# Experts of a mixture layer: gate, up and down matrices streamed as whole rows through a ring of one matrix

### Which function is being tuned?

```
D_MODEL, SEQ, N_EXPERTS, TOP_K, D_FF_EXPERT = 1024, 256, 8, 2, 3584

def moe_swiglu(h, router_w, w_gate, w_up, w_down):
    ...
    logits = (h @ router_w).astype(jnp.float32)
    top_val, top_idx = lax.top_k(logits, TOP_K)
    wts = jax.nn.softmax(top_val, axis=-1)
    gate = jnp.sum(jax.nn.one_hot(top_idx, N_EXPERTS, dtype=jnp.float32) * wts[..., None], axis=-2)
    def run(args):
        xc, gc = args
        a = jnp.einsum('nd,edf->nef', xc, w_gate)
        u = jnp.einsum('nd,edf->nef', xc, w_up)
        hid = jax.nn.silu(a) * u * gc[..., None].astype(xc.dtype)
        return jnp.einsum('nef,efd->nd', hid, w_down)
    ...
```

### What was edited?

Gate, then up, then down of an expert are each taken whole. A unit of gate or up is now one of the eight row slices k: every partition reads one full row of 3584 columns, 14 KB in one piece (1.75 MB a unit, 8 units a matrix). Before, a partition read pieces of 4 KB, and of 2 KB in the last step. A unit of down is 4 rows of 1024 per partition, 16 KB in one piece (2 MB a unit, 7 units), where it was 8 KB. The ring holds exactly one matrix (14.7 MB, as many bytes as before), and each load waits for the last unit under it of the matrix before. The whole gate of three token groups stands in six PSUM banks: banks 0 to 2 with 4 x 512 columns, banks 3 to 5 with 4 x 384; the up product then goes into the same banks, each once its silu has been read. Matmuls of gate and up have 512 or 384 columns instead of 256; those of down keep 256, and y is accumulated in banks 6, 7 and 0 over the whole matrix, so that it is copied once instead of added up three times. The store of y is issued behind up unit 0, the load of the next token rows behind up unit 2. The raw and split buffers of the earlier layers are laid out so that the ring overlaps them, and the reduction that finds the largest count of tokens of an expert moves ahead of the gather.

```diff
-STEPS = 4
-WIDE = 1024
+ROUNDS = ((0, 512), (2048, 384))
 LANES = 32
 GROUPS = 3
+ROWS = len(ROUNDS) * GROUPS
...
-PER_EXPERT = 42
-RING = 14
+DOWN_UNIT = 4
+DOWN_CHUNKS = D_E // P
+DOWN_UNITS = DOWN_CHUNKS // DOWN_UNIT
+COUNTED = 2 * (KC - 1) + DOWN_UNITS
...
-            deep = mb("deep", [P, RING - RAW, UNIT])
+            ring = mb("ring", [P, KC * D_E])
...
-            e_silu = mb("e_silu", [P, GROUPS, 256])
-            e_hid = mb("e_hid", [P, GROUPS, 256])
-            eT = mb("eT", [P, STEPS, GROUPS, KC, LANES])
+            e_hid = mb("e_hid", [P, GROUPS * D_E // 4])
+            eT = mb("eT", [P, DOWN_CHUNKS, CAPACITY])
...
-        def ring(k):
-
-            n = k % RING
-            if n < RAW:
-                return raw[:, (MOE_U + n) % RAW, :]
-            m = n - RAW
-            if m < 2 * SPLIT:
-                m = (MOE_U + m // 2) % SPLIT + SPLIT * (m % 2)
-            return deep[:, m, :]
+        def row(b):
+
+            col, n = ROUNDS[b // GROUPS]
+            at = GROUPS * col // 4 + (b % GROUPS) * n
+            return col, n, at, b % GROUPS
+
+        def gate_up_unit(k):
+            return ring[:, k * D_E:(k + 1) * D_E]
+
+        def down_unit(q):
+            return ring[:, q * DOWN_UNIT * D:(q + 1) * DOWN_UNIT * D]
+
+        def under(size_above, k, size):
+
+            return ((k + 1) * size - 1) // size_above
...
-        GATE, UP = 0, 3
-        down_at = ((6, 0), (7, 0), (5, 256))
-        down_end = (20, 32, 42)
+        down_banks = (6, 7, 0)
...
-            def load_ring(k, src, i, half):
-
-                first = isinstance(i, int) and i == 0
-                if not first or half or k >= RING:
-                    sp.wait_ge(ring_used, i * PER_EXPERT + (MOE_UNITS * half + k - RING + 1))
-                elif k < RAW:
-                    sp.wait_ge(lo_ready, MOE_U + k - RAW + 1)
+            def load_gate(k, src, i, half):
+
+                if isinstance(i, int) and i == 0 and not half:
+                    need = under(UNIT, k, D_E)
+                    sp.wait_ge(lo_ready, MOE_U - RAW + min(need + 1, RAW))
+                    if need >= RAW:
+                        sp.wait_ge(unit_used, MOE_U - SPLIT + min((need - RAW) // 2 + 1, SPLIT))
                 else:
-                    sp.wait_ge(unit_used, MOE_U - SPLIT + min((k - RAW) // 2 + 1, SPLIT))
-                sp.dma_start(ring(k).rearrange("p (a b) -> p a b", a=src.shape[1]), src).then_inc(ring_landed[k % RING], 16)
+                    sp.wait_ge(ring_used, i * COUNTED + (COUNTED * (EXPERTS * half - 1) + 2 * (KC - 1) + under(DOWN_UNIT * D, k, D_E) + 1))
+                sp.dma_start(gate_up_unit(k), src).then_inc(gate_landed[k], 16)
+
+            def load_up(k, src, i, half):
+
+                if k < KC - 1:
+                    sp.wait_ge(ring_used, i * COUNTED + (COUNTED * EXPERTS * half + k + 1))
+                else:
+                    sp.wait_ge(gate_done, i * ROWS + ROWS * (EXPERTS * half + 1))
+                sp.dma_start(gate_up_unit(k), src).then_inc(up_landed[k], 16)
+
+            def load_down(q, src, i, half):
+
+                k = under(D_E, q, DOWN_UNIT * D)
+                if k < KC - 1:
+                    sp.wait_ge(ring_used, i * COUNTED + (COUNTED * EXPERTS * half + KC - 1 + k + 1))
+                else:
+                    sp.wait_ge(up_done, i * ROWS + ROWS * (EXPERTS * half + 1))
+                sp.dma_start(down_unit(q).rearrange("p (m n) -> p m n", n=D), src).then_inc(down_landed[q], 16)
...
-                k = 0
-                for j in range(STEPS + 1):
-                    if j < STEPS - 1:
-                        for w in (eg, eu):
-                            for hf in range(4):
-                                load_ring(k, w[:, 2 * hf:2 * hf + 2, WIDE * j:WIDE * j + WIDE], i, half)
-                                k += 1
-                    elif j < STEPS:
-                        for hf in range(2):
-                            for w in (eg, eu):
-                                load_ring(k, w[:, 4 * hf:4 * hf + 4, WIDE * j:D_E], i, half)
-                                k += 1
-                    if j:
-                        chunks = KC if j < STEPS else KC // 2
-                        ed = moe_w_down[0, bass.ds(i, 1), WIDE * (j - 1):WIDE * (j - 1) + chunks * P, :].rearrange("a (p m) n -> p (a m) n", m=chunks)
-                        for hf in range(chunks // 2):
-                            load_ring(k, ed[:, 2 * hf:2 * hf + 2, :], i, half)
-                            k += 1
-                            if k == 18 and not first:
-                                store_y(i - 1, half)
-                            if k == 20 and not last:
-                                sp.wait_ge(x_stored, 64 * (half + 1))
-                                sp.wait_ge(sel_ready, i + (EXPERTS * half + 1))
-                                for t in range(4):
-                                    sp.dma_start(x_rows[LANES * t:LANES * t + LANES, :, :],
-                                                 x_sent[bass.ds(i * CAPACITY + CAPACITY, CAPACITY), LANE_COLS * t:LANE_COLS * t + LANE_COLS]
-                                                 .rearrange("(g s) c -> s g c", g=GROUPS)).then_inc(x_rows_landed, 16)
+                for k in range(KC):
+                    load_gate(k, eg[:, k, :], i, half)
+                for k in range(KC):
+                    load_up(k, eu[:, k, :], i, half)
+                    if k == 0 and not first:
+                        store_y(i - 1, half)
+                    if k == 2 and not last:
+                        sp.wait_ge(x_stored, 64 * (half + 1))
+                        sp.wait_ge(sel_ready, i + (EXPERTS * half + 1))
+                        for t in range(4):
+                            sp.dma_start(x_rows[LANES * t:LANES * t + LANES, :, :],
+                                         x_sent[bass.ds(i * CAPACITY + CAPACITY, CAPACITY), LANE_COLS * t:LANE_COLS * t + LANE_COLS]
+                                         .rearrange("(g s) c -> s g c", g=GROUPS)).then_inc(x_rows_landed, 16)
+                q = 0
+                for col, n in ROUNDS:
+                    chunks = 4 * n // P
+                    ed = moe_w_down[0, bass.ds(i, 1), col:col + 4 * n, :].rearrange("a (p m) n -> p (a m) n", m=chunks)
+                    for part in range(chunks // DOWN_UNIT):
+                        load_down(q, ed[:, DOWN_UNIT * part:DOWN_UNIT * (part + 1), :], i, half)
+                        q += 1
...
+                    for b in range(ROWS):
+                        col, n, at, g = row(b)
+                        act.wait_ge(gate_done, i * ROWS + (ROWS * EXPERTS * half + b + 1))
+                        nc.scalar.activation(e_hid[:, at:at + n], psum[:, b, 0:n], ACT.Silu).then_inc(e_silu_ready, 1)
...
+                def hidden(i, b):
+                    col, n, at, g = row(b)
+                    done = ROWS * EXPERTS * half + b + 1
+                    dve.wait_ge(up_done, i * ROWS + done)
+                    V.tensor_tensor(e_hid[:, at:at + n], e_hid[:, at:at + n], psum[:, b, 0:n], ALU.mult).then_inc(e_hid_ready, 1)
+                    dve.wait_ge(e_hid_ready, i * ROWS + done)
+                    m, chunks = 4 * col // (4 * P), 4 * n // P
+                    V.transpose(eT[:, m:m + chunks, LANES * g:LANES * g + LANES],
+                                e_hid[:, at:at + n].rearrange("p (a m) -> p m a", m=chunks)).then_inc(eT_ready, 1)
+
+                def copy_y(i):
+
+                    dve.wait_ge(ring_used, i * COUNTED + COUNTED * (EXPERTS * half + 1))
+                    if not isinstance(i, int) or i:
+                        dve.wait_ge(y_stored, i * 64 + 64 * (EXPERTS - 1) * half)
+                    elif half:
+                        dve.wait_ge(scatter_done, 4 * half)
+                    V.tensor_copy(y_e[:, 2, :], psum[:, down_banks[2], 0:256])
+                    V.tensor_copy(y_e[:, 0:2, :], psum[:, 6:8, 0:256]).then_inc(y_added, 1)
...
-                def landed_at(i, k):
-
-                    pe.wait_ge(ring_landed[k % RING], i * (16 * PER_EXPERT // RING) + 16 * ((u0 + k) // RING + 1))
-
-                def project(i, k, bank):
-
-                    for hf in range(4):
-                        landed_at(i, k + hf)
-                        w = ring(k + hf).rearrange("p (a b) -> p a b", a=2)
-                        for g in range(GROUPS):
-                            for c in range(2):
-                                kk = 2 * hf + c
+                def project(i, landed, k, order, before_row, done):
+
+                    pe.wait_ge(landed[k], i * 16 + 16 * (e0 + 1))
+                    w = gate_up_unit(k)
+                    for b in order:
+                        col, n, at, g = row(b)
+                        before_row(b)
+                        for t in range(4):
+                            last = M.matmul(psum[LANES * t:LANES * t + LANES, b, 0:n], sel[:, k, LANES * g:LANES * g + LANES],
```

(177 more changed lines are left out.)

21 lines of the change are left out of this document (removed).

### What does the profiler show before the change?

The page is one execution under the profiler, slowest core; times in us unless marked ns, Lnnn a source line. Parts: engine busy times, 40 slices in busy tenths (PEclk is TensorE's granted clock), DMA queues, the critical chain, the costliest instruction groups (busy, mean ns, idle before and its releaser), DMA issues.

```text
span 1523.8 us, 43086 instructions
## 1 busy us (share of the span) xinstructions
PE 1468.8 (96%) x20432; PEld 1094.0 (72%) x20432; DVE 465.7 (31%) x490; ACT 336.7 (22%) x376; POOL 82.3 (5%) x104
## 2 busy tenths in 40 slices
PE   7999899999999989999999999999999999999996
PEld 6999789999889988555555555557666667767754
DVE  4565754454555663102011101111101101111104
ACT  4656544343456653000000000000000000000001
POOL 2010310000101030200000000000000000000100
PEclk9999999999999999999999999999999999999999
DMA  9763366555757338899999999999999999999993
GB/s 331 240 213 134 111 211 232 179 172 166 228 171 247 119 111 315 293 407 411 382 407 410 385 398 411 385 391 410 385 393 411 380 395 410 379 397 411 412 395 140
DMA packets 163103, 471.52 MB, mean 309 GB/s; under 512 B 8477, under 2 KB 67125, under 8 KB 148592
## 3 DMA queue, kind: packets, MB, share of 16 engines
q1 hardware_dynamic: 157472, 449.44, 78.2%
q0 software_dynamic: 5456, 19.34, 3.9%
HBM read 459.99 MB, written 9.04 MB: 308 GB/s over the span
## 4 chain that ended last, share of the span: by engine, by line
PE 82%; DMA 12%; DVE 2%; POOL 1%; SPq 1%; ACT 1%; issue 1%; DVEq 0%; POOLq 0%
PE psum L1677 28%; PE psum L1725 14%; PE psum L283 10%; PE psum L285 10%; PE psum L284 10%; PE psum L1691 5%; DMA raw<-in_moe_w_up 5%; DMA deep<-in_moe_w_gate 3%; DMA deep<-in_moe_w_up 3%; POOL gates L541 1%; SPq L426 1%; DMA raw<-in_w_in 1%; PE psum L1660 1%; PE psum L1421 0%; PE psum L1470 0%
## 5 line engine op out<-in xcount | busy, mean ns | idle before, releaser
L1677 PE MATMUL psum<-deep,sel 128*32 128x256 f32 x6144 | 335.0, 379 | 3.4 <-DMA deep<-in_moe_w_gate 3.4
L1677 PEld LDWEIGHTS psum<-deep,sel 128*32 128x32 f32 x6144 | 208.1, 110 | 127.9 <-issue 3.5
L283 PE MATMUL psum<-xT_hi,w_hi 128*128 128x256 f32 (+1 forms) x800 | 227.7, 285 | 7.9 <-DVE xT_lo L903 7.9
L273 DVE TENSOR_TENSOR w_lo<-raw,w_hi 128x2048 fp32r<-128x2048 f32 (+3 forms) x88 | 197.9, 2254 | 109.3 <-ACT w_hi L266 109.3
L285 PE MATMUL psum<-xT_hi,w_lo 128*128 128x256 f32 (+1 forms) x800 | 225.3, 282 | 0.0
L284 PE MATMUL psum<-xT_lo,w_hi 128*128 128x256 f32 (+1 forms) x800 | 225.3, 282 | 0.0
L266 ACT ACTIVATE w_hi<-raw 128x2048 fp32r<-128x2048 f32 (+3 forms) x88 | 163.5, 1862 | 77.5 <-PE psum L285 66.0
L1677 PE MATMUL psum<-raw,sel 128*32 128x256 f32 x3072 | 170.3, 381 | 1.1 <-DVE sel L1173 1.1
L1725 PE MATMUL psum<-raw,eT 128*32 128x256 f32 x3072 | 169.0, 379 | 0.2 <-DMA raw<-in_moe_w_down 0.2
L1229 DVE TENSOR_TENSOR e_hid<-e_silu,psum 128x768 f32<-128x768 f32 x24 | 22.9, 955 | 465.4 <-issue 300.8
L283 PEld LDWEIGHTS psum<-xT_hi,w_hi 128*128 128x128 f32 (+1 forms) x800 | 151.8, 190 | 9.9 <-DVE xT_lo L903 8.6
(11 more groups left out here) (286 smaller groups left out, 1230.5 us busy)
## 6 DMA issues: line engine op xcount, KB each, us to landing
deep<-in_moe_w_up SPq DMA_DIRECT2D x72, 1024.0 KB, 18.5
deep<-in_moe_w_gate SPq DMA_DIRECT2D x72, 1024.0 KB, 18.5
raw<-in_moe_w_down SPq DMA_DIRECT2D x64, 1024.0 KB, 19.3
deep<-in_moe_w_down SPq DMA_DIRECT2D x48, 1024.0 KB, 17.0
raw<-in_moe_w_gate SPq DMA_DIRECT2D x40, 1024.0 KB, 22.4
raw<-in_moe_w_up SPq DMA_DIRECT2D x40, 1024.0 KB, 19.8
raw<-in_w_in SPq DMA_DIRECT2D x36, 1024.0 KB, 6.4
raw<-in_ffn_w_gate SPq DMA_DIRECT2D x10, 1024.0 KB, 5.5
```

The lines of the kernel that those rows point to most:

```text
L273: nc.vector.tensor_tensor(w_lo[0:parts, u % SPLIT, 0:n], raw[0:parts, u % RAW, 0:n], w_hi[0:parts, u % SPLIT, 0:n].bitcast(F32), ALU.subtr ...
L283: nc.tensor.matmul(o, lhs[0], rhs[0], start=start, stop=False)
L1677: last = M.matmul(psum[LANES * t:LANES * t + LANES, bank + g, 0:256], sel[:, kk, LANES * g:LANES * g + LANES], w[:, c, 256 * t:256 * t + 2 ...
```

### How long did it take before?

| | |
|---|---|
| time, median of 3 runs | 1528.81 us (1527.92 to 1530.68) |
| the profiled execution | 1526.13 us, span 1523.8 us |
| TensorE matmul busy | 1468.8 us (96%) |
| VectorE / ScalarE busy | 465.7 us (31%) / 336.7 us (22%) |
| DMA | 471.52 MB in 163103 packets, mean 309 GB/s |
| chain that ended last, by engine | PE 82%, DMA 12%, DVE 2% |
| busiest matmul group (L1677, gate and up) | 6144 instructions, 379 ns mean |

### Faster or slower?

Faster: a run takes 1.8% less time than it did.

| | before | after |
|---|---|---|
| time, median of 4 runs | 1528.37 us (1525.87 to 1530.68) | 1501.12 us (1500.29 to 1502.51) |
| span of the profiled execution | 1523.8 us | 1498.9 us |
| DMA packets | 163103 | 104313 |

The ratio is 0.9823 (0.9805 to 0.984): 27 us less, a gain of 1.8% that lies clear of the spread of the executions. The spans of the two profiled executions differ by 24.9 us; the profiled execution of the kernel before took 1526.13 us, at the quick end of that kernel's spread.

The account below looks back on a forecast made before the run. It took the weight queue, bytes over DMA rate, to bound the end; 8 x 1.7 = 14 us saved, plus 3 us for long pieces, less 3 us for the last unit, gave 1514 us, range 1499 to 1530.

Parts of the forecast that it names:

- That the queue sets the end before: Expert stage before the change: the last landing is set by bytes over DMA rate, not by TensorE.
- Some 30 us of waiting: Expert stage: 896.6 us long, against 867 us of matmuls for eight experts; some 30 us are waiting.
- The long pieces, sized at 3 us: Weight loads: 3 us more allowed as gain for 14 and 16 KB pieces.
- plain stretches 410 to 421 GB/s: Weight queue of the kernel before: the rate that plain stretches move, 410 to 421 GB/s.
- The 2 KB pieces: Each expert's last columns: move about 387 GB/s for 10 us; removing them saves 0.7 us per expert.
- the gap at 0.86 busy: Around 1010 us: engines 0.86 busy move 324 GB/s, with bunched freeing of four units; removal saves about 1 us per expert.
- The 3 us for a 2 MB last unit: End of experts: 3 us taken back because TensorE starts the last 2 MB unit only when all has landed.
- The little that wide matmuls save is hidden: Expert matmuls of 512 and 384 columns: same columns, and the little they save is hidden behind the DMAs.
- The silu, product and transpose of each bank under the next rows: Gate and up: silu, product and transpose per bank stay under the next rows' matmuls.
- The slow outcome, long pieces at 387 GB/s: Weight queue: long pieces at 387 GB/s instead of near 396 take 20 us more, 1549 us; slower had chance 0.15.

### Why the prediction had the direction right and the size half right

The forecast was 14 us less, 1514 us; the kernel took 1501.12, 27 us less and near the lower end of the range of 1499 to 1530. The path was right: the weight queue set the end, and a higher rate of it is the gain. The size was not: the length of the pieces, the largest part of the gain, was sized far too low.

**Main cause.** The expert stage of the kernel before was bound by the rate of the weight queue. The change reads whole rows of 14 KB and blocks of 16 KB instead of pieces of 2, 4 and 8 KB; that raises the queue's plain rate from some 408 to 423 GB/s for gate and up, and from 416 to 426 for down. TensorE's waits for weights, 17.9 us by the list, fall to none, and TensorE sets the end. With the short pieces put back into the changed kernel (and the more numerous transfers that this takes, 78 an expert instead of 23), it took 1518.36 instead of 1501.12 us: 17 of the 27 us gained. With TensorE's expert work cut (half of the columns left out in all but the first and last matmul of each accumulation), so that the queue sets the time, the same edit costs 26.5 us (1515.78 against 1489.24). Pieces of 3.5 KB for gate and up alone, in 39 transfers, gave 1517.54 us.

**That the queue sets the end before: right.** It was read from 1736 instructions in 100 us where 1860 fit. With TensorE's expert work cut the kernel before still took 1522.65 us (one execution), and issued its last load of weights at 1481.0 us instead of 1479.9.

**Some 30 us of waiting as the most to be had: right.** The floor was put at 867 us for eight experts; the stage now takes 870.3 us, where it took 896.6. Nearly the whole prize was collected, and it also capped the gain.

**The long pieces, sized at 3 us: the step that failed.** It put the gain from pieces of 14 and 16 KB at 3 us, beside 8 x 0.7 = 5.6 us for doing away with the 2 KB ones: some 9 us for all that the length of the pieces does. Measured, that is 17 us with the full work and 26.5 when the queue sets the time. The prediction took "plain stretches 410 to 421 GB/s" as one rate that the pieces of 4 and 8 KB share, charged only the 2 KB pieces, and gave the rest 3 us. The range was itself the effect: in the changed kernel with short pieces the lower figures (405 to 408) are gate and up, the higher (416 to 424) down. A cost per piece fits all of it. The kernel before, from 1052 to 1060 us, with 4 KB pieces:

```profile
1052.00:1060.00 8.00, 8.00 (x155) 5.84 (x148) 0.00 (x0) 0.00 (x0) 0.00 (x0) 1.00 1.03 408
```

From 404 GB/s at 3.5 KB and 426 at 16 KB, one of 16 engines spends 3584 / 25.25 = 141.9 ns and 16384 / 26.6 = 615 ns on a piece; the line through both is 27 bytes per ns and about 9 ns for each piece. It gives 385 GB/s for 2 KB (387 in the kernel before), 408 for 4 KB (408), 420 for 8 KB (416 to 421), 425 for 14 KB (423). The duration of single packets in the traces says the same without a fit: their medians from 700 to 1440 us are 85 ns for 2 KB, 142 for 3.5 KB, 161 for 4 KB, 312 for 8 KB, 536 for 14 KB and 613 for 16 KB; and a packet of 4 bytes takes 9. An engine handled 624 pieces an expert before and handles 184 now; 440 x 9.3 ns = 4.1 us an expert, some 31 us over the 7.7 experts that load while TensorE works. That is an estimate; with TensorE's work cut, the short pieces cost 26.5.

The Trainium skill, "DMA: Bandwidth & Descriptors", section "Why small descriptors are slow (HBM only)", has the same kind of cost, a fixed overhead for each packet in the DMA engine beside its bytes. The trace agrees that there is one, and shows it still at 4 KB, where a piece of 4096 bytes takes about 161 ns, of which about 9 are the piece's own; that size is the trace's.

**The 2 KB pieces (0.7 us an expert) and the gap at 0.86 busy (1 us an expert).** The first is part of the same effect. The second was about the right size: what the short pieces don't explain is 33.4 - 26.5 = 7 us with TensorE's work cut (1522.65 and 1489.24 us without and with the change, 1515.78 with the change and short pieces), and 8 us with the full work (1518.36 us against 1526.72 of the kernel before beside it). The prediction laid it to the bunched freeing of four units. That isn't shown: order, freeing and unit size changed together, and no run took one of them alone. A faster TensorE doesn't close the gap in the kernel before: from 1124 to 1132 us it shows 0.96 busy and 358 GB/s with TensorE's work cut, 0.96 and 356 with all of it.

**The 3 us for a 2 MB last unit: not paid.** Down's last units land while TensorE is still on earlier ones (DMA share 0.83 from 1400 to 1480 us). This cost would exist only if the queue still set the end.

**"The little that wide matmuls save is hidden": wrong in a small term.** An expert without waits took 108.78 us before (from 723.26 to 832.04 in the chain) and takes 108.42 with 512 and 384 columns. Once TensorE sets the end that shows: 0.36 x 8 = 2.9 us.

**The silu, product and transpose of each bank under the next rows: right.** In the changed kernel TensorE waits for none of them; its only waits are 1.0 us for the first token columns and, behind the stage, 1.2 us for the last y.

**The slow outcome, long pieces at 387 GB/s: did not happen.** Pieces of 14 and 16 KB are the fastest in any run here.

### What carries over to other kernels?

Where the DMA engines stand at full busy share in a stream of large transfers, sort the queue's rate by the length of the contiguous piece per partition before calling any of it the ceiling: here 2, 4, 8 and 14 KB gave 387, 408, 416 to 421 and 423 GB/s, which is some 9 ns a piece, although the kernel before moved 1 MB in every transfer. A layout that lets a partition read whole rows was worth rebuilding the loop order here; it needs accumulators that fit in PSUM. Then put two floors side by side, TensorE's instructions and the queue's bytes over its rate: the gain ends at the higher one (here, by the run with TensorE's work cut, the queue would bind again some 12 us below the new time).

### What did the runs show of the hardware?

- Transfers to 32 or 64 neighbouring partitions at a time ran at 218 GB/s from 700 to 760 us with the DMA engines at 1.01 busy, and made the kernel 35% slower (2070.34 us), though each piece was 14 or 16 KB. The Trainium skill, "SBUF — State Buffer", section "Door 1: The DMA port swizzle", says that partitions 0 to 31, and 0 to 63 as well, reach 8 of 16 ports, about 218 GB/s. The trace agrees in that stretch, with 218; later ones of the same run moved more, 297 from 1300 to 1400 us.
- Busy share doesn't show the loss to short pieces: it is 1.03 at 408 GB/s and 1.00 at 423.
- TensorE's granted clock fell where it had waited. In the kernel before it was 0.88 and 0.86 over the 192 matmul instructions behind waits of 3.3 and 3.4 us. From 1100 to 1200 us its mean is 0.93 in the changed kernel with that work cut, and 0.87 with short pieces as well, where TensorE waits for most units, against 1.00 in the changed kernel, which never waits there. The two levels are 1.2 and 2.4 GHz, so a mean between them is a mix.
- A DMA engine spent 9 ns (median) on a packet of 4 bytes and 161 on one of 4096, in the kernel before and in the changed one with short pieces alike.
